# Paired minima in the attention's catch-up, a plain block's product in the last set, and a first weight unit laid out by chunk

## The edit

1. VectorE's order of the minima gets its own count, `min_by`. At step 14 it now takes the minima of items 16 and 17 (before: 16), at step 15 those of 18 and 19 (before: 17 and 18), at step 16 that of 20 (before: 19 and 20). The orders of TensorE, ScalarE and GpSimd stay.
2. The last two operations of plain block 3 (`plain_hid(3)`) move, in both feed-forward stages, from ahead of the last pair of sets to the start of that pair's second set. ScalarE gets a wait for them ahead of its copies of the hidden blocks 18 to 21.
3. The first unit's gate and up columns, laid out before as all chunks of the one and then all of the other, now alternate by chunk; each part of the load is one run per partition instead of two, and the weights' indices follow (`2 * c + m` for `8 * m + c`).

```diff
+        def min_by(n):
+            return {14: 18, 15: 20}.get(n, issued_by(n))
...
         def chunk_cols(flat, i):
             a, b = W_CHUNKS[i]
-            return flat.rearrange("p (m n) -> p m n", m=2)[:, :, P * a:P * b]
+            return flat[:, 2 * P * a:2 * P * b]
...
                     # first_unit, the same in its three products
-                            pe.matmul(o, weight(wh, 0, 8 * m + c), xh[:, c, t], start=(c == 0), stop=False)
+                            pe.matmul(o, weight(wh, 0, 2 * c + m), xh[:, c, t], start=(c == 0), stop=False)
...
                 # ScalarE, ffn(k)
                 period(PAIRS - 1, 0, pair_block(PAIRS - 1))
                 period(PAIRS - 1, 1, pair_block(PAIRS - 1), ahead=False)
+                act.wait_ge(hid_ready, PLAIN * (k + 1))
                 for n in (1, 2):
                     rest_hi(n)
...
                     # VectorE, period
                     if ahead and not early:
                         set_sums(np_, ns)
+                    if not ahead:
+                        plain_hid(3)
                     out_of(p, slot, 0, block)
...
                 # VectorE, ffn(k)
-                plain_hid(3)
                 period(PAIRS - 1, 0, pair_block(PAIRS - 1))
                 period(PAIRS - 1, 1, pair_block(PAIRS - 1), ahead=False)
...
                 # VectorE, the attention's items
-                for ahead in range(issued_by(n - 1), issued_by(n)):
+                for ahead in range(min_by(n - 1), min_by(n)):
                     masked_min(ahead)
...
         # host, gate_up: for the first unit of ffn1 alone
+        if first_by_chunk:
+            plain[0] = plain[0].reshape(P, 2, C, P).transpose(0, 2, 1, 3).reshape(P, 2 * C * P)
```

More of the change, by code:

```diff
@@ L639, in first_unit @@
                         for o, t in zip(outs[m], cols):
-                            pe.matmul(o, weight(wl, 0, 8 * m + c), xh[:, c, t], start=False, stop=False)
+                            pe.matmul(o, weight(wl, 0, 2 * c + m), xh[:, c, t], start=False, stop=False)
                     pe.wait_ge(xl_ready, c + 1)
@@ L643, in first_unit @@
                         for o, t in zip(outs[m], cols):
-                            mm = pe.matmul(o, weight(wh, 0, 8 * m + c), xl[:, c, t], start=False,
+                            mm = pe.matmul(o, weight(wh, 0, 2 * c + m), xl[:, c, t], start=False,
                                            stop=(c == C - 1))
@@ L2399, in lay_out, with gate_up @@
     x_all = np.concatenate([a["x_prompt"].reshape(SEQ, D), a["x_sample"].reshape(NB * NT, D)])
-    def gate_up(g, u):
+    def gate_up(g, u, first_by_chunk):
         both = np.stack([g[0], u[0]]).reshape(2, C, P, NF, P)
         plain = both[:, :, :, :PLAIN].transpose(3, 2, 0, 1, 4).reshape(PLAIN, P, 2 * C * P)
+        if first_by_chunk:
+            plain[0] = plain[0].reshape(P, 2, C, P).transpose(0, 2, 1, 3).reshape(P, 2 * C * P)
         sets = both[:, :, :, PLAIN:].reshape(2, C, P, PAIRS, 2, P)
@@ L2430, in lay_out @@
         "xt": x_all.reshape(TOK, C, P).transpose(2, 1, 0),
-        "gu1": gate_up(a["ffn1_w_gate"], a["ffn1_w_up"]), "dn1": down(a["ffn1_w_down"]),
-        "gu2": gate_up(a["ffn2_w_gate"], a["ffn2_w_up"]), "dn2": down(a["ffn2_w_down"]),
+        "gu1": gate_up(a["ffn1_w_gate"], a["ffn1_w_up"], True), "dn1": down(a["ffn1_w_down"]),
+        "gu2": gate_up(a["ffn2_w_gate"], a["ffn2_w_up"], False), "dn2": down(a["ffn2_w_down"]),
         "wtok": np.stack([filled(cols(tok[h * 512:(h + 1) * 512, s:s + n]))
```

## The computation

```
x += 0.5 * swiglu(rmsnorm(x))                      # ffn1: 1024 -> 2 x 2816 -> 1024
z  = rmsnorm(x) @ w_in                             # gates, conv input, q, k, v, indexer
conv_out = gb * causal_conv3(gc * xv)
score = sum_h relu(q_idx_h . k_idx) * w_idx_h      # inadmissible keys -> -inf
sel   = top_k(score, n_sel)
attn  = softmax(q . k[sel] / 8) @ v[sel]           # 8 heads, 2 kv heads
x += concat(conv_out, attn) @ w_out
x += 0.5 * swiglu(rmsnorm(x))                      # ffn2, as ffn1
```

## The kernel as it stood

| what | before |
|---|---|
| median of 3 runs | 1163.43 us (1162.4 to 1164.34) |
| profiled execution's own time | 1166.49 us |
| its span | 1164.6 us |
| TensorE matmul busy | 1154.6 us (99%) |
| VectorE busy | 916.1 us (79%) |
| ScalarE busy | 526.1 us (45%) |
| GpSimd busy | 94.7 us (8%) |
| granted TensorE clock, mean | 0.994 |
| chain that ended last | TensorE 91%, VectorE 7% |

### Its profile

The page is one execution under the profiler, slowest core; times in us unless marked ns, Lnnn a source line. Parts: engine busy times, 40 slices in busy tenths (PEclk is TensorE's granted clock), DMA queues, the critical chain, the costliest instruction groups (busy, mean ns, idle before and its releaser), DMA issues.

```text
span 1164.6 us, 20299 instructions
## 1 busy us (share of the span) xinstructions
PE 1154.6 (99%) x7704; PEld 1107.3 (95%) x7704; DVE 916.1 (79%) x1402; ACT 526.1 (45%) x791; POOL 94.7 (8%) x130
## 2 busy tenths in 40 slices
PE   9999999999999999999999899999999999999999
PEld 9999999999999999867987679999999999999998
DVE  6998777877989982467998753798877778798996
ACT  6354444444445552361234452434444444454452
POOL 0000000000000000102473351000000000000000
PEclk9999999999999999999999899999999999999999
DMA  7212221222332233201321023321322222124222
GB/s 249 85 55 91 86 95 72 98 82 67 124 146 80 73 109 119 73 37 37 145 73 37 1 67 107 129 73 37 109 72 84 96 72 98 64 100 154 103 87 84
DMA packets 22992, 103.98 MB, mean 89 GB/s; under 512 B 3344, under 2 KB 6288, under 8 KB 13584
## 3 DMA queue, kind: packets, MB, share of 16 engines
q1 hardware_dynamic: 21792, 99.67, 24.2%
q10 hardware_dynamic: 1136, 3.43, 1.0%
HBM read 96.99 MB, written 6.10 MB: 89 GB/s over the span
## 4 chain that ended last, share of the span: by engine, by line
PE 91%; DVE 7%; issue 1%; ACT 1%; DVEq 0%; POOL 0%; ACTq 0%; POOLq 0%
PE ps L656 18%; PE ps L658 18%; PE ps L657 18%; PE ps L596 8%; PE ps L600 8%; PE ps L598 8%; PE ps L587 2%; PE ps L589 2%; PE ps L588 2%; DVE score L2063 1%; PE ps L854 1%; DVE top L2062 1%; DVE wl L1548 1%; PE ps L937 1%; PE ps L863 1%
## 5 line engine op out<-in xcount | busy, mean ns | idle before, releaser
L1102 ACT ACTIVATE wh<-raw 128x1024 fp32r<-128x1024 f32 (+4 forms) x206 | 202.4, 985 | 261.6 <-PE ps L658 142.9
L656 PE MATMUL ps<-xs,wh 128*128 128x320 f32 x976 | 300.2, 308 | 0.5 <-ACT snap L1102 0.5
L657 PE MATMUL ps<-xs,wh 128*128 128x320 f32 x976 | 300.2, 308 | 0.0
L658 PE MATMUL ps<-xs,wl 128*128 128x320 f32 x976 | 300.1, 308 | 0.0
L656 PEld LDWEIGHTS ps<-xs,wh 128*128 128x128 f32 x976 | 182.9, 187 | 1.0 <-issue 1.0
L658 PEld LDWEIGHTS ps<-xs,wl 128*128 128x128 f32 x976 | 182.9, 187 | 0.0
L657 PEld LDWEIGHTS ps<-xs,wh 128*128 128x128 f32 x976 | 182.9, 187 | 0.0
L596 PE MATMUL ps<-xh,wh 128*128 128x320 f32 x544 | 131.1, 322 | 0.0
L1672 DVE TENSOR_TENSOR wl<-raw,wh 128x1024 fp32r<-128x1024 f32 (+1 forms) x108 | 112.7, 1044 | 19.4 <-ACT wh L1102 18.3
L600 PE MATMUL ps<-xh,wl 128*128 128x320 f32 x544 | 124.7, 311 | 0.0
L598 PE MATMUL ps<-xl,wh 128*128 128x320 f32 x544 | 124.6, 311 | 0.0
(11 more groups left out here) (282 smaller groups left out, 2134.4 us busy)
## 6 DMA issues: line engine op xcount, KB each, us to landing
raw<-gu SPq DMA_DIRECT2D x42, 1024.0 KB, 4.8
raw<-dn SPq DMA_DIRECT2D x16, 1024.0 KB, 5.3
raw<-dn SPq DMA_DIRECT2D x12, 512.0 KB, 3.8
raw<-wconv SPq DMA_DIRECT2D x6, 1024.0 KB, 4.9
raw<-wout SPq DMA_DIRECT2D x4, 1024.0 KB, 4.8
x<-xt SPq DMA_DIRECT2D x12, 320.0 KB, 4.7
raw<-wtok SPq DMA_DIRECT2D x4, 840.0 KB, 4.3
x_keep<-x SPq DMA_DIRECT2D x8, 320.0 KB, 2.2
```

The lines of the kernel that those rows point to most:

```text
L656: pe.matmul(out, ah, bh, start=first, stop=False, skip_group_check=True)
L657: pe.matmul(out, ah, bl, start=False, stop=False, skip_group_check=True)
L658: return pe.matmul(out, al, bh, start=False, stop=last, skip_group_check=True)
L1102: return nc.scalar.activation(out, in_, ACT.Copy, scale=scale)
```

## Forecast, written ahead of the run

TensorE was taken to bound the kernel, so only its idle time and clock could give: 3.1 + 5.4 + 0.2 = 8.7 us off 1163.4 gives 1154.7, set at 1155.0 us for smaller waits, range 1153.0 to 1161.3.

## Timing with the edit

New time over old: 0.9947, so faster.

| what | before | after |
|---|---|---|
| median | 1163.45 us (1162.4 to 1165.07, 5 runs) | 1158.49 us (1158.2 to 1158.72, 5 runs) |
| ratio, 95% interval | | 0.9947 [0.9935, 0.9959] |
| span of the profiled execution | 1164.6 us | 1156.8 us |
| TensorE matmul busy | 1154.6 us | 1148.7 us |
| VectorE busy | 916.1 us | 915.8 us |

The medians are 4.96 us apart, the profiled spans 7.8 us. The ratio is the comparison on record; the quotient of the medians is 0.9957 and lies within its interval.

What follows compares the result with a forecast made beforehand.

Steps and rivals of the forecast that it cites:

- the term for the clock: 660 to 672 us: TensorE, busy 10.86 us at mean clock 0.50, would need half that at 2.4 GHz; 5.4 us off.
- the one for the product: Plain block's product, moved into the last pair's second set, may remove one TensorE wait for a snapshot; 0.2 to 0.3 us.
- The waits: Logits of items 18 and 19: 2.39 us wait shrinks to about 0.4; next pair's 1.14 us goes; 3.1 us off.
- That the shorter wait would leave the clock up: Behind the logits of items 18 and 19: the shorter wait leaves TensorE at 2.4 GHz, the condition for the 5.4 us.
- The layout: First unit's load: longer DMA runs, but first weights are there when the warm-up matmuls end; nothing counted.
- The other side: Clock falls anyway or elsewhere as long, and VectorE's later top-8 round and product eat the 3 us; about 1163.5 us.

## Afterwards

### Why the prediction was right in its direction and its places, and where its sum was off

Forecast were 1155.0 us and 8.5 us of gain; measured were 1158.49 us and 4.96 us, inside the range of 1153.0 to 1161.3. The direction and the places held. The sum had three terms and a zero; the term for the clock was five times too large, the one for the product five times too small. The shortfalls of the waits (0.5 us) and of the product (0.8 us) made up for part of the 4.3 us that the clock was overrated by; that is luck.

**The main cause: the two minima in pairs.** In the kernel before TensorE stood still for 2.39 us because item 17's minimum came behind a top-8 round and a weight split on VectorE, and 1.14 us more for item 19's. VectorE's timeline before, from the end of item 16's minimum to item 17's (the split itself waited 0.51 us for ScalarE):

```profile
657.14 0.42 DVE L2062 MAX8 top<-score 128x8 f32<-128x256 f32 x1
...
657.68 0.41 DVE L2063 MATCH_REPLACE8 score<-top,score 128x256 f32<-128x256 f32 x1
658.59 0.69 DVE L1557 TENSOR_TENSOR wl<-raw,wh 128x512 fp32r<-128x512 f32 x1 [0.51 <-ACT wh L1102]
659.20 0.55 DVE L2115 CUSTOM_DVE_ANT_0 rp<-ps,mask 128x384 f32<-128x384 f32 x1
```

With the order of the minima changed alone the kernel took 1159.61 us against 1164.26, that is 4.65 us. Of these, about 3.6 us are the waits and about 1.1 us the clock: with the late minimum kept but the idle time filled with useless matmuls, TensorE's mean clock was 0.998 to 1.000 and the kernel took 1163.20 us. The traces say the same without the differences between chips: from the transposes of item 15 to the column sums of the second feed-forward stage (TensorE's sums of the squares for its norm) the kernel with the idle time filled took 88.74 us at full clock, the four profiled kernels with the minima in pairs and no added wait 85.02 to 85.04 us, 3.7 us less.

**The waits, forecast 3.1 us, measured 3.6.** The prediction put the end of item 17's minimum at 657.8 us and the rest of the wait at 0.4 us; the trace after shows the logits waiting 0.33 us, and the next pair not at all. The half microsecond more is there because at full clock the waits before would have been longer than the profile showed: 1.66 us instead of 1.14 for the pair of items 20 and 21, and 0.18 us for the pair behind it and 0.99 us for ScalarE at the values, where the profile listed none.

**The clock, forecast 5.4 us, measured about 1.1: the step that failed.** The prediction said that the stretch from 660 to 672 us at 0.50 would take half its time at 2.4 GHz. Two things were wrong with it.

First, it took one profiled execution for the usual one. Of 28 executions of the kernel before, four had a mean clock of 0.994 like the profiled one (median 1166.38 us), and fourteen had 0.998 or more (medians 1163.96 and 1162.90). The profiled execution's own 1166.49 us beside a median of 1163.43 stood ahead of the prediction. The gain counts from the median. With the old order of the minima put back into the kernel after, there was an execution in which the clock was low in a single window of 4 us.

Second, even for the profiled execution half was too much, since half holds only where TensorE is what everything waits for. From the start of item 15's transposes to the start of the values' matmuls the kernel before took 19.05 us (656.97 to 676.02) with a low clock of 12 us and more; with the idle time filled and full clock it took 15.78 us (656.80 to 672.58). The low clock cost 3.3 us there, not 5.4 and more. In part the work itself didn't halve: from the logits of items 18 and 19 to the next transposes TensorE, with no wait between, took 4.58 us at 0.50 (659.91 to 664.49) and 2.58 us at full clock (659.90 to 662.48). And the waits for VectorE and ScalarE grew when TensorE was fast: those listed between the logits of items 18 and 19 and the values' matmuls were 1.14 us before and 2.83 us in all with the idle time filled (1.66, 0.18 and 0.99). In the kernel after the same stretch takes 12.06 us (656.68 to 668.74), and VectorE is busy 10.39 of the 12 us from 660 on.

The Trainium skill, "TensorE: Matmul & The Clock Gate", under "HAM oscillation — how this bites in real kernels", describes the same mechanism, a wait (there for a DMA) that lets the array's clock fall to half, and charges half of the throttled time for it. The trace agrees on the mechanism (0.57 in the 4 us behind an added wait of 1.82 us). On the price the measurement decides: 3.3 us for at least 12 us at 0.50, where half would be 6.

**That the shorter wait would leave the clock up** held: mean clock 1.000 in all five executions of the kernel after, in all four with the pairs alone, and in all nine with the layout or the product's place put back. A wait of 1.82 us put back on purpose beside the paired minima brought the clock down again in some executions (0.998 to 1.000, 1160.71 us).

**The product of the plain block, forecast 0.2 us, measured about 1.0.** The prediction named the right wait, TensorE for a snapshot. But it took the idle time of one row as the price. In the first feed-forward stage before, the matmul ahead starts at 270.30 us and the one behind at 270.86; their neighbours are 0.15 us apart, so 0.41 us were lost where 0.25 are listed. And the row said two times, one in each stage (270.86 and 1003.22 us). With the product back in its old place the kernel took 1159.23 us, with the layout back instead 1158.24. The traces show the product's part apart from everything else: from the column sums at about 24 us to the first matmul of L596 (L600 after) at about 288 us, the four profiled kernels with the old place took 264.00 to 264.06 us, the four with the new one 263.57 to 263.58; from the column sums of the second feed-forward stage to the end of the span, 415.56 to 415.62 us against 415.09 to 415.16. That is 0.46 and 0.47 us on average, 0.9 us together. The chain of waits of the kernel before, 262 to 276 us (start, duration, what), shows how the product did it:

```profile
265.93 0.83 DVE hid L1647
...
267.59 0.69 DVE sums L1684
...
269.48 0.41 DVE hid L1706
...
270.30 0.43 ACT snap L1102
270.86 0.39 PE ps L656
```

L1647 is the first operation of that product. It delays the sums (L1684) and the half result (L1706); ScalarE stands behind that with its tanh and comes late to the snapshot.

**The layout, forecast nothing,** showed nothing: 1158.24 us without it and 1158.49 us with it in another set of runs, ratios 0.9952 and 0.9947 with intervals that overlap, and column sums that start at 24.40 us on average in the four profiled kernels with the old layout and at 24.41 in the four with the new one. The reason given, that the first weights are there when the warm-up matmuls end, held in all eight, but it leaves out the second chunk's. The warm-up took 6.74 us in the execution that the prediction read; in the seven other profiled ones it took 5.36 to 5.83 us, and in two of the four with the old layout TensorE then waited 0.35 and 0.63 us for the second chunk's weights. What is gained there can be given back at the column sums, whose squares VectorE has no sooner: with the new layout TensorE waited 0.21 to 0.63 us there, with the old one at most 0.19.

**The other side,** a clock that falls all the same and new waits on VectorE that eat the 3 us saved, didn't come. The waits of 0.43 us for a minimum and of 0.72 us for ScalarE at the values, which the profile after lists and the one before doesn't, are new in part only: with the old order and the idle time filled, at full clock, the same two were 0.18 and 0.99 us. The low clock had hidden them.

The parts, 4.65 us and 1.0 us, add up to 5.6 us where the medians of the result are 4.96 us apart. They come from three sets of runs, and the ratio's interval [0.9935, 0.9959] holds both. How much the clock alone is worth is the loosest figure: the interval behind it is 0.998 to 0.9999, that is 0.1 to 2.3 us. The kernel before at a mean clock of 1.000 gives nearly the same by another way, 1162.90 us (two executions) against a median of 1164.25 on the same chip, 1.4 us.

### What to carry to other kernels

Where a matmul needs two buffers at once, let the engine that frees them free both back to back; the second one decides. Before a stretch at low clock is priced, compare the profiled execution's time with the median, and ask what would end last in that stretch at full clock: at most half of the time comes back, and only where nothing else is close behind. A wait on the busiest engine can cost more than its idle row says (0.25 us listed, 0.46 us of the stage here); measure it from start to start.

### What the runs showed of the hardware

The same program's low clock lasted from nearly nothing to about 14 us (an estimate from the mean clock, 1.000 to 0.994 of some 1164 us), and it fell behind the first long wait in one execution and behind the second in another. So one trace tells that a wait can bring the clock down, not how long it stays there. The warm-up of 32 matmul records at the start varied too: it took 5.36 to 6.74 us in the eight profiled kernels, with nothing changed in it.
